# The last tile of a decoder layer's down projection in three pieces of columns, with its own final norm and a store in two halves

**Profiler page.** The page is one execution under the profiler, slowest core; times in us unless marked ns, Lnnn a source line. Parts: engine busy times, 40 slices in busy tenths (PEclk is TensorE's granted clock), DMA queues, the critical chain, the costliest instruction groups (busy, mean ns, idle before and its releaser), DMA issues.

```text
span 767.4 us, 11377 instructions; the slowest of 8 cores (763.2 to 767.4 us)
## 1 busy us (share of the span) xinstructions
PE 709.1 (92%) x3720; PEld 354.4 (46%) x3720; DVE 497.3 (65%) x733; ACT 370.9 (48%) x605; POOL 245.2 (32%) x263
## 2 busy tenths in 40 slices
PE   1888898979699899999999999999999999999995
PEld 1343343435344455555555555555554444444442
DVE  2648679786898888878887878887884042222222
ACT  4499778775754555555545555555552011111011
POOL 5053123404144345525534434433435010000000
PEclk9999899999999999999999999999999999999998
DMA  9998385919995166236144134044038653233321
GB/s 202 179 298 148 107 182 145 226 27 156 230 243 153 50 83 83 27 58 82 18 67 56 11 45 56 4 53 56 2 56 165 125 184 113 87 111 111 109 83 55
DMA packets 77161, 81.41 MB, mean 106 GB/s; under 512 B 31247, under 2 KB 61583, under 8 KB 77086
## 3 DMA queue, kind: packets, MB, share of 16 engines
q0 software_dynamic: 35472, 24.55, 25.9%
q1 hardware_dynamic: 41630, 56.13, 25.4%
HBM read 79.30 MB, written 19.32 MB: 129 GB/s over the span
## 4 chain that ended last, share of the span: by engine, by line
PE 68%; DVE 10%; issue 8%; ACT 5%; DMA 5%; POOL 2%; DVEq 0%; SPq 0%; ACTq 0%; POOLq 0%
PE ps L896 33%; PE ps L958 20%; PE ps L890 9%; PE ps L874 4%; ACT sb_arena L979 4%; DMA sb_H<-ffn_down 3%; DVE sb_arena L1310 3%; DMA sb_xa<-xp 1%; DVE sb_arena L1375 1%; PE ps L790 1%; DVE sb_arena L1249 1%; DVE sb_arena L1217 1%; ACT L979 1%; DVE sb_arena L1292 1%; DVE sb_arena L1232 1%
## 5 line engine op out<-in xcount | busy, mean ns | idle before, releaser
L1375 DVE SCALAR_TENSOR_TENSOR sb_arena<-ps,sb_vecs,sb_arena 128x832 f32<-128x832 f32 (+4 forms) x384 | 284.7, 773 | 63.8 <-ACT sb_arena L979 53.6
L896 PE MATMUL ps<-sb_H,sb_xa 128*128 128x418 bf16 (+1 forms) x1536 | 274.6, 339 | 2.5 <-DMA sb_H<-sb_arena 2.5
L979 ACT ACTIVATE sb_arena<-ps,sb_vecs 128x512 f32<-128x512 f32 (+3 forms) x164 | 151.1, 924 | 158.3 <-PE ps L896 134.8
L896 PEld LDWEIGHTS ps<-sb_H,sb_xa 128*128 128x128 bf16 x1536 | 150.2, 98 | 125.2 <-issue 3.3
L979 ACT ACTIVATE sb_arena<-sb_arena 128x832 f32<-128x832 f32 (+5 forms) x126 | 102.8, 831 | 191.0 <-DVE sb_arena L1431 158.2
L641 POOL TENSOR_TENSOR sb_arena<-sb_arena 128x832 bf16<-128x832 f32 (+1 forms) x72 | 125.0, 1736 | 192.2 <-ACT sb_arena L979 152.7
L596 POOL TENSOR_SCALAR sb_stats<-sb_stats 128x1 f32<-128x1 f32 x51 | 17.3, 338 | 249.3 <-ACT sb_arena L979 249.0
L890 PE MATMUL ps<-sb_H,sb_xa 128*128 128x512 bf16 x384 | 86.6, 379 | 0.0
L1431 DVE TENSOR_TENSOR sb_arena<-ps,sb_arena 128x1024 f32<-128x1024 f32 x17 | 20.8, 1224 | 93.5 <-PE ps L958 93.5
L958 PE MATMUL ps<-sb_arena 128*128 128x512 bf16 x340 | 78.9, 379 | 0.0
L958 PE MATMUL ps<-sb_H,sb_arena 128*128 128x512 bf16 x340 | 78.0, 379 | 0.8 <-DMA sb_H<-ffn_down 0.8
(11 more groups left out here) (79 smaller groups left out, 504.1 us busy)
## 6 DMA issues: line engine op xcount, KB each, us to landing
sb_xa<-ffn_up POOLq DMA_DIRECT2D x24, 512.0 KB, 10.9
x1s<-sb_arena SPq DMA_DIRECT2D x17, 512.0 KB, 5.0
sb_arena<-x1s SPq DMA_DIRECT2D x17, 512.0 KB, 4.1
y<-sb_arena SPq DMA_DIRECT2D x17, 512.0 KB, 2.9
sb_xa<-xp SPq DMA_DIRECT2D x16, 512.0 KB, 7.4
sb_arena<-xp SPq DMA_DIRECT2D x16, 512.0 KB, 5.0
sb_arena<-ffn_down POOLq DMA_DIRECT2D x5, 512.0 KB, 14.3
sb_arena<-w_in POOLq DMA_DIRECT2D x2, 1024.0 KB, 24.9
```

Of the source, the lines that this page charges most:

```text
L896: ins = e.matmul(bk[:, SLOT_AT + n0 * i:SLOT_AT + n0 * i + UP_N[i]], lhsT=wt[:, kc, :], rhs=H[:, kc, c0 + n0 * i:c0 + n0 * i + UP_N[i]], s ...
L979: return e.activation(out=out, in_=in_, func=func, **kw)
L1375: e.scalar_tensor_tensor(out=o_, in0=i_, scalar=vcol(V_FCW, a * 48 + ch), in1=o_, op0=ALU.mult, op1=ALU.add).then_inc(s["v_ut"], 1)
```

**Timings so far.**

| what | value |
|---|---|
| median of three runs | 771.13 us (771.08 to 771.73) |
| the profiled execution | 769.0 us, span of its slowest core 767.4 us |
| spans of the eight cores in it | 763.2 to 767.4 us |
| busy in the span: PE, DVE, ACT, POOL | 92%, 65%, 48%, 32% |
| DMA | 81.41 MB, mean 106 GB/s |

**Computes.**

```
def rmsnorm(x, g):
    xf = x.astype(jnp.float32)
    y = xf * lax.rsqrt(jnp.mean(xf * xf, axis=-1, keepdims=True) + EPS)
    return (y * g.astype(jnp.float32)).astype(x.dtype)
...
x = x + jnp.einsum('bsf,fd->bsd', jax.nn.gelu(gate) * val, ffn_down)
...
y_prompt = rmsnorm(xp, final_g)
y_sample = rmsnorm(xs, final_g)
```

**Patch.** Only the last tile, j = 16, is handled in another way. Tiles 0 to 15 keep their instructions.

- TensorE computes the tile in three pieces of output columns, 0 to 511, 512 to 767 and 768 to 1023, each with 24 matmuls and its own count of `pe_down`, so 72 matmuls in place of 48, and the same number of columns in all. Each piece has a bank of its own; the third lies in the pair of banks that would follow (the key ("down", 17), which is new).
- VectorE adds the residual to a piece as soon as that piece is done, and right behind it multiplies the piece by the norm's weight into `yb`. Once the power is there, it multiplies each half of 512 columns by it, with a tensor_scalar in place.
- ScalarE squares each piece, with an accumulator of its own (`y_part`), and writes the squares to `xa[:, 3, :]`.
- GpSimd adds epsilon to the first sum of squares, then adds the second and the third, and raises to the power -0.5.
- SP issues two stores of 128 x 512, each after its half is scaled.
- The wait for the store of tile 14, which frees `yb[0]`, moves from ScalarE to VectorE for this tile.

```diff
@@ -40,6 +40,9 @@
 B_MAIN, B_SAMP, B_STATE, B_HIST, B_HI, B_LO, NB = 0, 512, 1024, 1280, 1344, 1408, 1472
 
 N1_PE = 8
+
+Y_PIECES = ((0, 512), (512, 768), (768, 1024))
+Y_BANKS = ((0, 0), (0, 512), (1, 0))
 
 NPAIR = 24
 NST = 12
@@ -310,7 +313,7 @@
     number_up(1, 0)
     for pr, si in UP_ORDER[4:]:
         number_up(pr, si)
-    for j in range(NTILES):
+    for j in range(NTILES + 1):
         use_two(("down", j), "v_yadd", j + 1)
 
     es = ExitStack()
@@ -419,6 +422,7 @@
         wdc = H[:, :, 0:512]
         wdd = H[:, 0:WD_D, C_REST:C_REST + D]
         gfr = xa[:, 2, :]
+        y_squares_out = xa[:, 3, :]
 
         cd = Carver(0, NACC * 2 * LMAX + 128)
         xr = [cd.f32(D) for _ in range(3)]
@@ -433,6 +437,14 @@
         def stat(kind, j, i):
             n = kind * 3 * NTILES + 3 * j + i
             return stats[:, n:n + 1]
+
+        def y_part(i):
+
+            return stats[:, 160 + i:161 + i]
+
+        def y_sum(i):
+
+            return stats[:, 164 + i:165 + i]
 
         def bank_of(key):
             n = bank_no[key] % 8
@@ -563,13 +575,19 @@
 
                 for j in range(3):
                     load_x1(j)
-                for j in range(NTILES):
+                for j in range(NTILES - 1):
                     r = tile_row(j)
                     q.wait_ge(s["v_yst"], j + 1)
                     e.dma_start(out=y_d[r:r + 128, :], in_=yb[j % 2]).then_inc(s["out_y%d" % (j % 2)], 16)
                     if j + 3 < NTILES:
                         load_x1(j + 3)
-                q.wait_ge(s["out_y0"], 16 * 9)
+                j = NTILES - 1
+                r = tile_row(j)
+                for i in range(2):
+                    cols = slice(512 * i, 512 * i + 512)
+                    q.wait_ge(s["v_yst"], j + 1 + i)
+                    e.dma_start(out=y_d[r:r + 128, cols], in_=yb[j % 2][:, cols]).then_inc(s["out_y%d" % (j % 2)], 16)
+                q.wait_ge(s["out_y0"], 16 * 10)
                 q.wait_ge(s["out_y1"], 16 * 8)
                 q.wait_ge(s["out_state"], 96)
                 q.wait_ge(s["out_ffn"], 16)
@@ -726,9 +744,18 @@
                         for i in range(WD_C):
                             e.dma_start(out=wdc[:, 2 * i:2 * i + 2, :], in_=down_v[:, WD_A + WD_B + i, :].rearrange("p (h n) -> p h n", h=2)).then_inc(s["in_wdc%d" % (i // 2)], 16)
                     gate_mult(pr, si)
-                for j in range(NTILES):
+                for j in range(NTILES - 1):
                     q.wait_ge(s["a_ysq"], j + 1)
                     rstd(2, j, "p_yr")
+                j, done = NTILES - 1, 2 * NTILES - 2
+                q.wait_ge(s["a_ysq"], j + 1)
+                e.tensor_scalar(out=y_sum(0), in0=y_part(0), scalar1=EPS, scalar2=None, op0=ALU.add).then_inc(s["p_yr"], 1)
+                for i in (1, 2):
+                    q.wait_ge(s["a_ysq"], j + 1 + i)
+                    q.wait_ge(s["p_yr"], done + i)
+                    e.tensor_tensor(out=y_sum(i), in0=y_sum(i - 1), in1=y_part(i), op=ALU.add).then_inc(s["p_yr"], 1)
+                q.wait_ge(s["p_yr"], done + 3)
+                e.tensor_tensor(out=stat(2, j, 2), in0=y_sum(2), in1=mhalf[:, :], op=ALU.pow).then_inc(s["p_yr"], 1)
 
             @block.tensor
             def _(e):
@@ -950,6 +977,15 @@
                 for pr, si in UP_ORDER[4:]:
                     up_mm(pr, si)
 
+                def down_last(j):
+                    bks = (two(("down", j)), two(("down", j + 1)))
+                    for (a, b), (n, at) in zip(Y_PIECES, Y_BANKS):
+                        half, off = a // 512, a % 512
+                        for c in range(24):
+                            ins = e.matmul(bks[n][:, at:at + b - a], lhsT=actT[:, c, j * 128:(j + 1) * 128], rhs=wd_of(c, half)[:, off:off + b - a],
+                                           start=(c == 0), stop=(c == 23))
+                        ins.then_inc(s["pe_down"], 1)
+
                 def down_mm(bk, j, chunks):
                     for half in range(2):
                         for c in chunks:
@@ -966,10 +1002,11 @@
                     down_mm(two(("down", j)), j, range(WD_A + WD_B))
                 for j in range(4):
                     down_mm(two_of(("down", j)), j, range(WD_A + WD_B, 24)).then_inc(s["pe_down"], 1)
-                for j in range(4, NTILES):
+                for j in range(4, NTILES - 1):
                     bk = two(("down", j))
                     q.wait_ge(s["p_gm"], up_no(NPAIR - 1, 1 if 128 * (j + 1) <= UP_C[2] else 2) + 1)
                     down_mm(bk, j, range(24)).then_inc(s["pe_down"], 1)
+                down_last(NTILES - 1)
 
             @block.scalar
             def _(e):
@@ -1194,6 +1231,10 @@
                     if j >= 2:
                         q.wait_ge(s["out_y%d" % (j % 2)], 16 * (j // 2))
                     act(yb[j % 2], xr[j % 3], AF.Square, scale=1.0 / 32.0, accum_out=stat(2, j, 0)).then_inc(s["a_ysq"], 1)
+                j = NTILES - 1
+                for i, (a, b) in enumerate(Y_PIECES):
+                    q.wait_ge(s["v_yadd"], j + 1 + i)
+                    act(y_squares_out[:, a:b], xr[j % 3][:, a:b], AF.Square, scale=1.0 / 32.0, accum_out=y_part(i)).then_inc(s["a_ysq"], 1)
 
             @block.vector
             def _(e):
@@ -1433,6 +1474,22 @@
                     q.wait_ge(s["p_yr"], 2 * j + 2)
                     e.scalar_tensor_tensor(out=yb[j % 2], in0=xr[j % 3], scalar=stat(2, j, 2), in1=gfr, op0=ALU.mult,
                                            op1=ALU.mult).then_inc(s["v_yst"], 1)
+                j = NTILES - 1
+                q.wait_ge(s["in_r%d" % (j % 3)], 16 * (j // 3 + 1))
+                q.wait_ge(s["out_y%d" % (j % 2)], 16 * (j // 2))
+                for i, (a, b) in enumerate(Y_PIECES):
+                    n, at = Y_BANKS[i]
+                    q.wait_ge(s["pe_down"], j + 1 + i)
+                    x = xr[j % 3][:, a:b]
+                    e.tensor_tensor(out=x, in0=two_of(("down", j + n))[:, at:at + b - a], in1=x, op=ALU.add).then_inc(s["v_yadd"], 1)
+                    q.wait_ge(s["v_yadd"], j + 1 + i)
+                    e.tensor_tensor(out=yb[j % 2][:, a:b], in0=x, in1=gfr[:, a:b], op=ALU.mult).then_inc(s["v_yg"], 1)
+                q.wait_ge(s["p_yr"], 2 * NTILES + 2)
+                for i in range(2):
+                    cols = slice(512 * i, 512 * i + 512)
+                    q.wait_ge(s["v_yg"], (1, 3)[i])
+                    e.tensor_scalar(out=yb[j % 2][:, cols], in0=yb[j % 2][:, cols], scalar1=stat(2, j, 2), scalar2=None,
+                                    op0=ALU.mult).then_inc(s["v_yst"], 1)
     return nc
 
 
```

More of the change, by code:

```diff
@@ L114 @@
     "v_zero", "v_der", "v_n1xn", "v_zxs", "v_tap", "v_stap", "v_xcb", "v_f1", "v_f", "v_fs", "v_scan", "v_mix",
-    "v_oh", "v_x1", "v_n2xn", "v_ut", "v_yadd", "v_yst",
+    "v_oh", "v_x1", "v_n2xn", "v_ut", "v_yadd", "v_yg", "v_yst",
     "p_set", "p_half", "p_n1r", "p_n2r", "p_yr", "p_gap", "p_pw", "p_a2", "p_olc", "p_hc", "p_gm",
```

**Predicted.** TensorE sets the pace, so only the 8.2 us behind its last instruction can shorten. Terms: -0.80 - 0.64 - 0.9 + 0.06 + 0 = -2.3 us, taking the median from 771.13 to 768.8 us, range 768.0 to 770.3.

**Outcome.** The kernel needs nearly the same time, 0.32% less.

The changed kernel took 767.98 us (median of 8 runs), the kernel before 771.11 beside it; the ratio on record is 0.9968, with a 95% interval of 0.9954 to 0.9983. That ratio compares the fast runs alone (one run of the kernel before was slow, 797.17 us) and is not the quotient of the two medians, which is 0.9959. It was timed again later (experiment 8): 0.9972, 0.9954 to 0.9989. So it is faster by 0.3%, and the interval says 1.3 to 3.5 us. The forecast was 768.8 us, 2.3 us less than before, in a range of 768.0 to 770.3.

What follows compares the result with a forecast made beforehand.

Steps and rivals of the forecast that it cites:

- the handovers: Between engines behind the last matmul: 0.08 to 0.15 us each, their number on the path unchanged, no term in the sum.
- TensorE, +0.06 us: Last tile's matmuls: 24 additional ones at 2.4 ns each cost 0.06 us, bounds 0 to 0.1.
- Residual and square, -0.80 and -0.64: Last add on VectorE and last square on ScalarE, 256 columns for 1024: 0.80 and 0.64 us saved.
- GpSimd, 0: Epsilon step becomes one 128 x 1 add on the path: -0.04 to +0.35 us, taken as 0.
- Scale and store, -0.9: Final scale and store in two halves: landing at t + 3.1, t the first scale's start; 0.9 us saved, 0.5 to 0.95.
- The sum, -2.3: All terms against the profiled execution: 2.3 us less, from 1.4 at the dear end to 2.5 at the cheap end.
- the fixed parts: Rival, last tile: GpSimd's add costs +0.35 us, the halves save only 0.5; gain 1.5 us or less; 10%.
- both that rest on weight loads: Rivals, last tile's narrow matmuls: 25 ns late each, gain 1.1 us, 5%; or loads unhidden, 2.4 us slower, 3%.
- the last add would wait for VectorE: Rival, last residual: VectorE still multiplying piece two costs 0.4 us, 1.9 gained, 769.2 us; 2 of the 80%.
- the spacing of narrow matmuls: Last tile: skill's 81 ns at 128 columns would add 1.2 us in all; left out for the trace's 56 ns.
- a DMA's cost: Final stores: skill's 2.0 us per DMA lands the second half at t + 3.5, saving 0.5; not in the sum.

Runs made afterwards that it cites:

- experiment 8: The changed kernel again without an edit, timed beside the kernel before: ratio 0.9972 (0.9954 to 0.9989).
- experiment 4: The changed kernel with tiles 4 to 15 also in matmuls of 256 columns: ratio to the kernel before 0.9991 (0.9969 to 1.0013).
- experiment 1: The changed kernel with the last tile's product, residual and squares whole again, weight and half stores kept: ratio to the kernel before 0.9994 (0.9975 to 1.0012).
- experiment 3: The changed kernel with one store of 512 KB behind both scales: ratio to the kernel before 0.9990 (0.9966 to 1.0014).
- experiment 7: The changed kernel with pieces of 512, 384 and 128 columns, ScalarE scaling and storing the second half: ratio to the kernel before 0.9957 (0.9941 to 0.9974).

**Why the prediction was right, point by point.**

The mechanism and the sum were right. Two of its steps missed, the handovers and the last term, and both made the gain smaller than forecast, by about 0.2 us together.

- **TensorE, +0.06 us.** Measured 10.58 - 10.52 = 0.06, and experiment 4 gives 2.5 ns for each additional matmul, where 2.4 was taken.
- **Residual and square, -0.80 and -0.64.** The add takes 0.42 and the square 0.42 us (0.44 and 0.42 forecast). From start to start the steps lost 0.85 and 0.60 us, and experiment 1, which puts them back, has 1.41 for the pair.
- **GpSimd, 0.** The add takes 0.19 us in place of 0.22. The step came out at +0.04, since one of the handovers grew.
- **Handovers: the prediction said that their number on the path does not change and gave them no term in the sum. The number was right, the cost was not, by a few hundredths.** The last add on GpSimd waits twice (for the square and for its own sum before), and the first scale waits twice (for the power and for the weight's product): 0.20 us from the end of the accumulator's read to GpSimd, where it was 0.15, and 0.17 from the power to the scale, where it was 0.10. ScalarE lost one wait, 0.10 for 0.14. Together about +0.08 us.
- **Scale and store, -0.9: the term that was mis-sized.** Measured -0.60 on the slowest core, and from 4.48 to 3.73 = -0.75 as the median of eight. The prediction's own working gave 3.96 - 3.1 = 0.86. Two things in it fell short. A scale of 512 columns takes 0.48 us where the cast's 0.43 was taken, so the first store is issued at t + 0.56 and not at t + 0.51. And on the slowest core the two stores took 0.81 us to the first data and 1.5 us of data, where the one store, in slices of the same width, took 0.76 and 1.40. By the median of eight cores the time from the first issue to the end of the span is 3.17 us, and 3.12 with the one store. That the halves overlap (experiment 3), and that the last byte and not the second issue sets the end (experiment 7), was right.
- **The sum, -2.3.** By the tails it is -2.17 + 0.06 = -2.1 us, by the two timed comparisons -2.5 and -2.2, by the mean span of the cores in experiment 8 -2.2. That the time came within 0.2 us of the forecast is partly luck: the intervals of both comparisons reach from about 1 to 3.5 us. The tails are what bears the forecast out.

Of the rivals, the fixed parts did not eat the pieces (experiment 1: 1.41 us for them), and the pace of 0.109 us removes both that rest on weight loads (experiment 4). That the last add would wait for VectorE is ruled out by its 1.67 us of idle time ended by TensorE.

Both places where the prediction weighed the Trainium skill can be read now. On the spacing of narrow matmuls (TensorE: Matmul & The Clock Gate, Back-to-back issue gap) the measurement decides against 81 ns at 128 columns: it was 56 ns in a run of 24 with a weight load each (no longer one was tried), and 109 ns at 256 columns over twelve tiles. On a DMA's cost (DMA: Bandwidth & Descriptors, Anatomy of one DMA) the estimate from the Trainium skill was a saving of 0.5 us, the one from the trace 0.9, and 0.6 to 0.75 was measured, in between. That estimate has a store of 256 KB land 2.6 us behind its issue; in the changed kernel the two land after 2.1 and 2.3 us, and the second was issued 0.1 us later than forecast (t + 1.0).

**What to carry to other kernels.**

Where one engine sets the pace to the very end, look at what follows its last instruction: that chain is not covered by anything, and its links shrink with the size of the last piece, here by 1.4 us for three pieces and 0.26 more with a last piece of half the size. Take out of the last step what does not need the late value (the weight, about 0.4 us). A final store can be cut in two so that its data begins to flow sooner, but its end is then set by the bytes; a sooner second issue and a third store gave nothing.

Effects below 1 us are lost in runs whose cores end 5 us apart. Measure them on all cores from the same instruction to the end, and compare the mean span of all cores, not only the slowest.

**What was not expected of the hardware.**

- A wait whose condition has long been met is not free where it stands on the path: 0.05 to 0.07 us each, by the extra entry in the chain (1.37 us against 1.32 from residual to square, with and without it, and 0.17 against 0.10 from the power to the scale). These stand behind the wait that ends last. One that stands ahead of it, as VectorE's wait for the weight in the kernel before, adds no entry to the chain. All this is read from rows; no run takes such a wait away and nothing else.
- A small GpSimd tensor_tensor add (0.19 us) is not slower than the tensor_scalar beside it (0.22), while the power takes 0.57 for the same 128 x 1.
- A tensor_scalar of 512 float32 columns with its scalar from SBUF takes 0.48 us, beside 0.43 for a cast of the same size.
